# Norm scale kept in PSUM in place of its statistic, all scalings on VectorE, and a PSUM bank reserved for norms

**Profiler page.** The page is one execution under the profiler, slowest core; times in us unless marked ns, Lnnn a source line. Parts: engine busy times, 40 slices in busy tenths (PEclk is TensorE's granted clock), DMA queues, the critical chain, the costliest instruction groups (busy, mean ns, idle before and its releaser), DMA issues.

```text
span 1618.5 us, 25417 instructions; the slowest of 8 cores (1613.5 to 1618.5 us)
## 1 busy us (share of the span) xinstructions
PE 1479.9 (91%) x8548; PEld 696.4 (43%) x8548; DVE 942.3 (58%) x1660; ACT 492.7 (30%) x739; POOL 181.7 (11%) x253
## 2 busy tenths in 40 slices
PE   1679999999999995698889998999899999999998
PEld 1224554455554442243444444444344444444443
DVE  2256666566666664465546554455466666666666
ACT  1552111111111125755646775054521111111110
POOL 2141000000000012300001220121200000000000
PEclk9889999999999997799999999999999999999999
DMA  9943333443333132456225555464322222122105
GB/s 169 241 91 57 66 66 57 69 71 66 66 66 57 36 92 104 91 130 147 48 60 141 128 141 163 78 157 78 53 40 40 39 40 40 35 34 37 26 1 208
DMA packets 35787, 134.69 MB, mean 83 GB/s; under 512 B 5072, under 2 KB 5200, under 8 KB 33616
## 3 DMA queue, kind: packets, MB, share of 16 engines
q0 software_dynamic: 22560, 79.88, 29.1%
q1 hardware_dynamic: 13104, 53.18, 9.9%
HBM read 191.95 MB, written 20.97 MB: 132 GB/s over the span
## 4 chain that ended last, share of the span: by engine, by line
PE 82%; ACT 4%; DMA 4%; issue 4%; DVE 4%; POOL 1%; DVEq 0%; ACTq 0%; POOLq 0%; SPq 0%
PE ps L852 49%; PE ps L912 19%; PE ps L1101 3%; DMA arena<-wts 3%; PE ps L1090 3%; PE ps L944 2%; PE ps L889 2%; PE ps L1059 1%; ACT arena L1145 1%; PE ps L1036 1%; DMA arena<-xin 1%; DVE arena L1326 1%; DVE arena L1263 1%; POOL arena L1559 1%; ACT arena L1173 0%
## 5 line engine op out<-in xcount | busy, mean ns | idle before, releaser
L852 PE MATMUL ps<-arena 128*128 128x512 bf16 (+1 forms) x4096 | 925.0, 374 | 20.7 <-DMA arena<-wts 6.1
L852 PEld LDWEIGHTS ps<-arena 128*128 128x128 bf16 x4096 | 397.4, 99 | 461.8 <-issue 52.9
L1326 DVE SCALAR_TENSOR_TENSOR arena<-ps,arena 128x512 f32<-128x512 f32 (+1 forms) x792 | 515.8, 713 | 7.2 <-PE ps L912 6.7
L912 PE MATMUL ps<-arena 128*128 128x512 bf16 (+1 forms) x1584 | 364.0, 370 | 29.6 <-DVE arena L1326 17.2
L1156 ACT ACTIVATE arena<-ps 128x512 f32<-128x512 f32 (+1 forms) x198 | 113.4, 573 | 810.6 <-PE ps L852 810.5
L1318 DVE TENSOR_TENSOR arena<-arena,ps 128x512 bf16<-128x512 f32 (+1 forms) x198 | 130.3, 658 | 371.6 <-PE ps L852 345.2
L912 PEld LDWEIGHTS ps<-arena 128*128 128x128 bf16 x1584 | 153.3, 98 | 206.5 <-issue 57.6
L1544 POOL DMA_DIRECT2D arena<-wts x150 | 80.2, 537 | 1117.3 <-PE ps L852 572.2
L1145 ACT ACTIVATE arena<-arena 128x512 bf16<-128x512 f32 (+1 forms) x108 | 80.3, 776 | 43.3 <-DVE arena L1263 23.0
L1263 DVE TENSOR_TENSOR arena<-arena 128x512 f32<-128x512 f32 (+1 forms) x92 | 60.9, 683 | 53.0 <-ACT arena L1136 37.1
L1221 ACT ACTIVATE arena<-ps 128x1024 bf16<-128x1024 f32 (+2 forms) x96 | 76.5, 830 | 15.6 <-PE ps L1036 15.4
(11 more groups left out here) (94 smaller groups left out, 692.1 us busy)
## 6 DMA issues: line engine op xcount, KB each, us to landing
arena<-wts POOLq DMA_DIRECT2D x150, 512.0 KB, 6.5
arena<-xin SPq DMA_DIRECT2D x8, 1024.0 KB, 14.0
xspill<-arena SPq DMA_DIRECT2D x4, 2048.0 KB, 6.5
arena<-xspill SPq DMA_DIRECT2D x4, 2048.0 KB, 14.3
yoT<-arena SPq DMA_DIRECT2D x32, 256.0 KB, 2.2
arena<-ebias SPq DMA_DIRECT2D x12, 640.0 KB, 6.2
arena<-ebias SPq DMA_DIRECT2D x8, 768.0 KB, 4.5
nkT<-arena SPq DMA_DIRECT2D x8, 256.0 KB, 5.0
```

Source lines behind the costliest of these rows:

```text
L852: mm = e.matmul(bank_ap(b)[:, 0:n], lhsT=w[:, kc, cs], rhs=xnview(kc, t), start=kc == 0, stop=kc == 7)
L912: mm = e.matmul(bank_ap(bk)[:, 0:n], lhsT=w[:, jj, m * 128:(m + 1) * 128], rhs=HB[:, HB_TURN[which, b, t] % 2, jj, 0:n], start=jj == 0, st ...
L1326: e.scalar_tensor_tensor(out=xview(m, t), in0=bank_ap(BANK["dn", which, b, t, m])[:, 0:n], scalar=DER[:, 6 * which + 2, m, cond:cond + 1], ...
```

**Timings so far.**

- median of 3 runs: 1619.88 us (1619.43 to 1619.92)
- the profiled execution: its time, span of its slowest core: 1620.03 us, 1618.5 us
- TensorE busy: 1479.9 us (91%)
- VectorE busy: 942.3 us (58%)
- ScalarE busy: 492.7 us (30%)
- GpSimd busy: 181.7 us (11%)
- TensorE on the chain that ended last: 82% of the span
- TensorE busy in 100 to 120 us / 200 to 500 us / 600 to 640 us: 13.34 of 20 / 297.85 of 300 / 23.76 of 40

**Task.**

```python
def rms_norm(x, g):
    xf = x.astype(jnp.float32)
    y = xf * lax.rsqrt(jnp.mean(xf * xf, axis=-1, keepdims=True) + EPS)
    return (y * g.astype(jnp.float32)).astype(x.dtype)

def modulate(h, shift, scale):
    return h * (1.0 + scale) + shift

def swiglu(h, w_gu, w_dn):
    a, u = jnp.split(h @ w_gu, 2, axis=-1)
    return (jax.nn.silu(a) * u) @ w_dn

def trunk_layer(x, mod, lp, k_ctx=None, v_ctx=None):
    sh1, sc1, g1, sh2, sc2, g2, sh3, sc3, g3 = mod
    h = modulate(rms_norm(x, lp['g_ff1']), sh1, sc1)
    x = x + 0.5 * g1 * swiglu(h, lp['w_ff1_in'], lp['w_ff1_out'])
    h = modulate(rms_norm(x, lp['g_mix']), sh2, sc2)
    ...   # one projection of h, pooling and attention branches, gates
    x = x + g2 * (merged @ lp['w_out'])
    h = modulate(rms_norm(x, lp['g_ff2']), sh3, sc3)
    x = x + 0.5 * g3 * swiglu(h, lp['w_ff2_in'], lp['w_ff2_out'])
```

**Change tried.** The scalings of norms 2 to 9, 12 and 13 that GpSimd did (chunks 3 and 7) go to VectorE. Ln and Exp write in place into the bank of the statistic, and the scalings read it there, so that bank is free for another use only after the last scaling (before: after Ln). Ring `N` is bank 4 alone, for the norms 0 to 9 and 13; in the blocks in which these run, `dn` goes round the three banks 5, 6 and 7 (`DN3`), elsewhere round four as before. The ring `d1` of the projections that follow loses bank 4.

```diff
-NORMS += [Norm(t, 0, t, "pppppppa", "vvvp", "a") for t in (2, 3, 4)]
-NORMS += [Norm(5 + t, 1, t, "pa", "vvvp", "a") for t in range(5)]
-NORMS += [Norm(10 + t, 2, t, "pa", "v" if t < 2 else "vvvp", "a") for t in range(4)]
+NORMS += [Norm(t, 0, t, "pppppppa", "v", "a") for t in (2, 3, 4)]
+NORMS += [Norm(5 + t, 1, t, "pa", "v", "a") for t in range(5)]
+NORMS += [Norm(10 + t, 2, t, "pa", "v", "a") for t in range(4)]
...
         first, last = which == 0 and b == 0, b >= NBLK - 1
+        down = rings["DN3"] if b == 0 or which == 0 and last else rings["DN"]
...
             if first and step + 1 < ntt:
-                run_all(norm_order(o, NORMS[step + 1], rings["B"]))
+                run_all(norm_order(o, NORMS[step + 1], rings["N"]))
...
-                o.put("dn", which, prev[0], tiles[prev[1]], m, bank=rings["DN"].next())
+                o.put("dn", which, prev[0], tiles[prev[1]], m, bank=down.next())
...
-    rings = {"A": Ring([0, 1, 2, 3]), "B": Ring([4, 5]), "C": Ring([6, 7]), "DN": Ring([4, 5, 6, 7])}
+    rings = {"A": Ring([0, 1, 2, 3]), "B": Ring([4, 5]), "C": Ring([6, 7]), "DN": Ring([4, 5, 6, 7]),
+             "N": Ring([4]), "DN3": Ring([5, 6, 7])}
...
-    d1, s1 = Ring([0, 1, 2, 3, 4, 5]), Ring([6, 7])
+    d1, s1 = Ring([0, 1, 2, 3, 5]), Ring([6, 7])
...
+        def rstd_ap(i):
+            return bank_ap(BANK["stat", i])[:, 0:TT_ALL[NORMS[i].tile][1]]
...
-                take_bank(b, sig["ln"], after("rstd", i))
+                take_bank(b, *SC_AT[i, 7])
...
             def rstd(i):
-                n = TT_ALL[NORMS[i].tile][1]
-                r = RS[:, i % 2, 0:n]
-                if i >= 2:
-                    for c in range(8):
-                        q.wait_ge(*SC_AT[i - 2, c])
                 q.wait_ge(sig["consts"], 2)
                 q.wait_ge(sig["stat"], i + 1)
-                e.activation(out=r, in_=bank_ap(BANK["stat", i])[:, 0:n], func=AF.Ln, bias=EPSC,
+                e.activation(out=rstd_ap(i), in_=rstd_ap(i), func=AF.Ln, bias=EPSC,
                              scale=1.0).then_inc(sig["ln"], 1)
                 q.wait_ge(sig["ln"], i + 1)
-                e.activation(out=r, in_=r, func=AF.Exp, scale=-0.5).then_inc(sig["rstd"], 1)
+                e.activation(out=rstd_ap(i), in_=rstd_ap(i), func=AF.Exp, scale=-0.5).then_inc(sig["rstd"], 1)
...
             def sc(i, c):   # VectorE
-                                in1=RS[:, i % 2, 0:n], op=ALU.mult).then_inc(sig["sc_v"], 1)
+                                in1=rstd_ap(i), op=ALU.mult).then_inc(sig["sc_v"], 1)
```

More of the change, by code:

```diff
@@ L303, in gate_up @@
             if riders:
-                o.put(*o.rider[gu], bank=rings["DN"].next())
+                o.put(*o.rider[gu], bank=down.next())
                 if jj == 1:
@@ L333, in ff_order @@
                 o.put("spill", t)
-            side.append((prev[1], norm_order(o, NORMS[5 + t], rings["B"], gap=4)))
+            side.append((prev[1], norm_order(o, NORMS[5 + t], rings["N"], gap=4)))
         if prev and prev[1] == ntt - 1:
@@ L483, in make_order @@
     ada_order(o, range(0, 4), bank)
-    o.put("stat", 0, bank=rings["B"].next())
+    o.put("stat", 0, bank=rings["N"].next())
     ada_order(o, range(4, 8), bank)
@@ L524, in make_order @@
     weave(wg, 14.0, norm_order(o, NORMS[12], rings["B"], gap=4), 20.0)
-    left = ff_order(o, 1, (0, 1, 2, 3), rings, [(3, norm_order(o, NORMS[13], rings["B"], gap=4))])
+    left = ff_order(o, 1, (0, 1, 2, 3), rings, [(3, norm_order(o, NORMS[13], rings["N"], gap=4))])
     assert not left and o.loaded == len(o.wseq)
@@ L557 @@
     "consts condb qg "
-    "sq_a sq_p sq_v stat ln rstd sc_v sc_p xn_a xn_v "
+    "sq_a sq_p sq_v stat ln rstd sc_v xn_a xn_v "
     "ada adap mod der gate up sil hb dn y "
@@ L662, in build_program @@
         XH = mem(oXH, 8192, F32, "p (c t) -> p c t", c=8)
-        RS = mem(oRS, 4096, F32, "p (s t) -> p s t", s=2)
         TB = {2: mem(oTB, 4096, F32, "p (s t) -> p s t", s=2), 8: mem(oG, 16384, F32, "p (s t) -> p s t", s=8)}
@@ L1552, in sq @@
                                 op=ALU.mult).then_inc(sig["sq_p"], 1)
[L1554 to L1560, removed]
             def psum(half, g, lvl):
@@ L1605, in kvc @@
                 e.dma_start(out=KCT, in_=ck_d[:, :, :]).then_inc(sig["ld_kct"], 16)
-            do = dict(wload=wload, sq=sq, sc=sc, psum=psum, pedge=pedge, mixconst=mixconst, kvc=kvc)
+            do = dict(wload=wload, sq=sq, psum=psum, pedge=pedge, mixconst=mixconst, kvc=kvc)
             for kind, *at in o.steps:
```

**Outcome.** Slower: a run takes 1.1% more time than it did.

The changed kernel takes 1638.33 us (median of 5 runs, 1637.41 us the lowest) beside 1619.92 us for the kernel before in the same session: a ratio of 1.011, 95% interval 1.0097 to 1.0123. The run of 1801.54 us is a disturbed one and is left out of the ratio.

What follows compares the result with a forecast made beforehand. TensorE's matmuls were taken to bound both FFNs, with waits around the norms for the chain and VectorE's evictions. The terms 3.8 + 4.3 + 3 - 2 summed to +9 us, giving 1629 us, range 1621 to 1637.

Steps and rivals of the forecast that it cites:

- Now it stops at the fourth until the first eviction: First block, norms 3 and 4: TensorE halts at the fourth down product until VectorE's first eviction, at 108.78 and 124.64 us.
- The 3.8 us for norm 3 and 4.3 for norm 4: First block: losses because gate and up products run only after the wait; 116.6 us for 112.8, 126.7 for 122.4.
- Norm 2 already waits there: about nothing: First block, norm 2: TensorE already waited at that place before the change, so about no loss.
- 3 us more: Half steps elsewhere: three banks cost some 0.3 us in each of about ten exposed ones, 3 us together.
- Shorter chains give back perhaps 2 us: Norm chains, no place named: being shorter, they return perhaps 2 us of the loss.
- The other side: End of first FFN: statistics start before evictions, saving 4 us in three or four norms, about 1613 us; faster: 0.11.
- A GpSimd scaling of 1.26 us becomes a VectorE one of 0.69: Norm scalings moved off GpSimd: each takes 0.69 us in place of 1.26, a gain expected to count little.

**Why the prediction was right in kind and too small.**

The main cause: in the blocks in which norms run, the down products of the FFN had three PSUM banks in place of four. Putting only the new rings into the kernel before took it from 1619.06 to 1642.06 us; giving the down products a fourth bank in the changed kernel (taken from the gate and up products) brought it from 1638.33 to 1616.10 us, with everything else of the change in place.

The losses by stage below are by landmarks: the start of each norm's Ln and of each gate product's Silu, as the median over the eight cores, less the same in the kernel before. The step that failed is the sizing of the waits: the forecast charged 8.1 us to the first block and 3 to the other blocks with three banks, where 13.7 and 6.8 were lost, and it put the projections' lost bank at nothing, where 3.9 were lost.

- **"Now it stops at the fourth until the first eviction."** Right. After the statistic of norm 3 TensorE ran three down products and stood idle 8.82 us, since VectorE had eight scalings to do ahead of the first eviction. This wait was there with the new rings alone, too (8.58 us).
- **The 3.8 us for norm 3 and 4.3 for norm 4.** Too small; here most of the sum failed. From the Ln of norm 3 to that of norm 4 the loss was 5.8 us (8.06 - 2.24), and about the same again, 5.6, from there to the end of the block. For norm 3 the idle time ended about where I had put it (110.1 us; it was 113.86, with norm 3's statistic at 101.85 where it had been at 97.90), but I gave the sixteen gate and up products behind it 4.2 us, and on the slowest core they took 5.64 (4.9 to 5.3 on the others), against 3.62 in the group after. The granted clock there was 0.96 from 103 to 109 us, in which TensorE ended its down products and fell idle, and 0.50 from 109 to 117 us: the idle stretch left TensorE at the lower of its levels (1.2 and 2.4 GHz) for most of the group, and the wait came ahead of that group rather than behind it. The Trainium skill, "TensorE: Matmul & The Clock Gate", Part 1, has the two levels and the fall after idling; this trace agrees. The four down products behind took 2.4 us in place of 1.7, among it a second wait of 0.32 ahead of the fourth.
- **"Norm 2 already waits there: about nothing."** Wrong: 1.9 us from its Ln to that of norm 3, and 1.3 with the new rings alone. There too the fourth down product came 1.7 us after the third, at 89.88 us, and the sixteen products behind it took 5.69 us, before 4.86. Another 1.2 us were lost ahead of that Ln; the changed kernel with only the order of its first block moved does the same work up to there and does not show them, so they seem to be chance.
- **"3 us more" for the half steps elsewhere.** The mechanism was right but a half step cost more than the 0.3 us charged: 0.5 to 0.9 us in each of four in the last block of the first FFN (2.7 in all), 0.35 to 0.5 in each of three in the first block of the second. But that second block lost 4.1 us, and the other 2.8 came where norm 13's scalings stand between the evictions, as in the first block: there TensorE waited 2.30, 0.88 and 1.76 us for evictions, before 2.10 and 0.25. The sum had no such term. The longest of these waits, before and changed:

```profile
1175.95 1.01 PE L912 MATMUL ps<-arena 128*128 128x512 bf16 x2 [2.10 <-DVE arena L1326]
1185.35 0.59 PE L917 MATMUL ps<-arena 128*128 128x512 bf16 x2 [2.30 <-DVE arena L1326]
```

- **"Shorter chains give back perhaps 2 us."** 3.1 and 3.6 us came back around norms 5 to 9 and norm 13. What shortened them beside the scalings was not tried one by one.
- **Not in the sum at all:** 3.9 us between the norms 9 and 10, where the projections have five banks in place of six. That loss stays with four down banks (from -6.9 to -1.8). The bank was not given back alone, but the traces point to it: in the first projections TensorE waits once for VectorE's normalisation of the keys (L1358), which empties one of these banks, 2.7 us in all six kernels with five banks and 0.9 us in the two with six. Core 5, 672 to 740 us, before and changed (us in total, times, longest):

```profile
PE ps L852 <- DVE arena L1358: 1.1, 2, 0.9
PE ps L857 <- DVE arena L1358: 3.5, 2, 2.7
```

- **The other side, statistics that start early on a free bank, for 1613 us.** They did start early: in norms 5 to 9 the statistic (L889) waited 8.9 us for evictions before, and in the changed kernel no such wait is listed. But the down products' own wait rose from 12.0 to 25.1 us, and the net gain was the 3.1 us above. With four down banks it was 16.0 us, the norms 5 to 9 took 6.3 us less than before (from -0.6 to -6.9), and the kernel 1616.10. The gain was real, and the three banks hid half of it. Core 5, the last block of the first FFN to the first projections, first two lines before, third changed, last with four down banks:

```profile
PE ps L889 <- DVE arena L1326: 8.9, 3, 4.2
PE ps L912 <- DVE arena L1326: 12.0, 5, 3.8
PE ps L917 <- DVE arena L1326: 25.1, 18, 3.1
PE ps L918 <- DVE arena L1327: 16.0, 10, 2.5
```

- **"A GpSimd scaling of 1.26 us becomes a VectorE one of 0.69."** True beside GpSimd's squares only because the scale moved to PSUM. Moving the scalings alone, with the scale in SBUF, took the kernel to 1633.82 us.

The sum of the landmarks: 13.7 + 2.7 - 3.1 + 3.9 - 3.6 + 4.1 = +17.7 us, beside 18.4 measured; forecast were 9. That the miss was not larger is partly luck: 6.7 us came back where 2 were expected.

**What to carry to other kernels.**

Before a bank is taken from a ring, count how many results the producer must have taken away before it gets to its next independent piece of work: one bank fewer here put sixteen independent matmuls behind a wait they used to cover, for two of the norms in the first block, and let the clock fall ahead of them. A new buffer should come from the ring whose consumer is prompt (here gate and up, which on three banks waited once, for 1.3 us, in the first block), not from the one whose consumer stands in a queue behind other work. And a move of work between engines is priced with what the freed engine will then do at the same time.

**What the runs showed of the hardware that was not expected.**

VectorE and GpSimd slowed each other when VectorE read both operands from SBUF while GpSimd read its own there: eight scalings with both operands in SBUF took 10.81 us beside seven squares on GpSimd, which took 9.77; with one operand in PSUM it was 5.46 and 7.03. Where four squares ran back to back, two scalings took 5.36 us with both operands in SBUF and 1.27 with one in PSUM; the squares took 4.03 us in both. In the kernel before this hardly showed, since GpSimd's own scalings kept its squares until later (0.73 us a scaling in norm 2). The Trainium skill, "SBUF — State Buffer", "Who interferes with whom", says that a VectorE instruction with two SBUF inputs contends with a GpSimd instruction that reads SBUF, and one with at most one SBUF input doesn't. The trace agrees on both, with the numbers above. So a scale in PSUM can be worth a bank when GpSimd is busy, and this is most likely the 0.7% between the whole change and the same with the scale in SBUF: the latter loses 4.0 us more in norm 2 and 4.1 us more in norm 12, where GpSimd's squares run beside the scalings. In norm 2 TensorE there waited 10.9 us behind the scalings (core 5), with the scale in PSUM 6.2 (slowest core).
